# A two-layer decoder trunk: another order of the norm's steps in the convolution stage

### Which function is being tuned?

```python
def rms_norm(x, g):
    xf = x.astype(jnp.float32)
    y = xf * lax.rsqrt(jnp.mean(xf * xf, axis=-1, keepdims=True) + EPS)
    return (y * g.astype(jnp.float32)).astype(x.dtype)

def conv_mixer(h, prev, w_conv_in, conv_w, w_conv_out):
    T = h.shape[1]
    b, c, xi = jnp.split(h @ w_conv_in, 3, axis=-1)
    u = c * xi
    up = jnp.concatenate([prev.astype(u.dtype), u], axis=1)
    v = conv_w[0] * up[:, 0:T] + conv_w[1] * up[:, 1:T + 1] + conv_w[2] * up[:, 2:T + 2]
    y = (b * v) @ w_conv_out
    return y, up[:, -CONV_STATE:]
```

### What was edited?

In the list CONV, for t = 2 and 3, the norm sums of tile t + 1 and its root stand ahead of unit (0, t), where the sums stood inside that unit, behind its second product, and the root behind the unit. For t = 1 the sums stay inside the unit, now behind its first product. The squares of planes 0 to 3 of tile t + 2 come behind unit (0, t) instead of behind its taps, those of planes 4 to 7 behind unit (1, t). On VectorE the order is the same as before: unit, scales 0 to 3, taps, unit, scales 4 to 7, taps.

```diff
--- before.py
+++ after.py
@@ -163,18 +163,21 @@
         ("unit", 1, 0, 1), ("root", 1), ("scale", 1, 0, 8), ("taps", 1, 0), ("square", 2, 0, 8)]
 for _t in range(1, NTL):
     _next = _t + 1 if _t < NTL - 1 else None
-    CONV.append(("unit", 0, _t, _next))
-    if _next:
-        CONV += [("root", _next), ("scale", _next, 0, 4)]
-    CONV.append(("taps", 0, _t))
+    if _next and _t > 1:
+        CONV += [("sum", _next), ("root", _next)]
+    CONV.append(("unit", 0, _t, _next if _t == 1 else None))
+    if _next and _t == 1:
+        CONV.append(("root", _next))
     if _t < NTL - 2:
         CONV.append(("square", _t + 2, 0, 4))
-    CONV.append(("unit", 1, _t, None))
+    if _next:
+        CONV.append(("scale", _next, 0, 4))
+    CONV += [("taps", 0, _t), ("unit", 1, _t, None)]
+    if _t < NTL - 2:
+        CONV.append(("square", _t + 2, 4, 8))
     if _next:
         CONV.append(("scale", _next, 4, 8))
     CONV.append(("taps", 1, _t))
-    if _t < NTL - 2:
-        CONV.append(("square", _t + 2, 4, 8))
     if _t == 1:
         CONV.append(("consts",))
     if _t == 2:
@@ -525,7 +528,7 @@
                     mm = e.matmul(ps[:, b3[which], 0:n], lhsT=w[:, k, :], rhs=H[:, k, c0:c1],
                                   start=k == 0, stop=k == NCH - 1)
                 mm.then_inc(*done("cin_ps", m, ti, which))
-                if which == 1 and inside is not None:
+                if which == (1 if ti == 0 else 0) and inside is not None:
                     norm_sums(0, inside)
 
         def project_add(kind, ready, src, tiles, key, npl, ti, ms, ws, between=None):
```

### Where does the old version spend its time?

One profiled execution on the slowest core, in us unless ns is written; L12 is line 12 of the kernel. 1 busy time (PEld: TensorE's weight loads), 2 busy tenths in 40 slices (PEclk: granted clock), 3 DMA queues, 4 the chain that ended last, 5 costly groups with the idle time before them and its releaser, 6 DMA issues.

```text
span 1417.1 us, 27424 instructions; the slowest of 8 cores (1414.1 to 1417.1 us)
## 1 busy us (share of the span) xinstructions
PE 1372.9 (97%) x8774; PEld 812.6 (57%) x8774; DVE 864.2 (61%) x1611; ACT 619.7 (44%) x1246; POOL 365.4 (26%) x457
## 2 busy tenths in 40 slices
PE   5899999999999999999999999999999999999997
PEld 1345555666666666666656444456666666666655
DVE  2766566776655554455577457778665665456655
ACT  3522223435215540255445678863521552045565
POOL 1000001033044412333101222213315430335115
PEclk9999999999999999999999999999999999999999
DMA  8459334031232232223624998863122222222235
GB/s 198 128 66 149 45 46 61 12 50 23 38 45 31 38 50 34 31 39 51 67 27 65 142 136 134 135 98 60 24 40 44 38 46 47 38 31 44 38 79 190
DMA packets 62825, 94.16 MB, mean 66 GB/s; under 512 B 15680, under 2 KB 31680, under 8 KB 62656
## 3 DMA queue, kind: packets, MB, share of 16 engines
q0 software_dynamic: 45696, 68.86, 33.5%
q1 hardware_dynamic: 16992, 23.54, 6.9%
HBM read 148.96 MB, written 14.30 MB: 115 GB/s over the span
## 4 chain that ended last, share of the span: by engine, by line
PE 90%; DVE 3%; issue 2%; DMA 2%; ACT 2%; SPq 0%; POOL 0%; DVEq 0%; ACTq 0%; POOLq 0%
PE ps L615 36%; PE ps L542 26%; PE ps L525 11%; PE ps L747 8%; PE ps L566 4%; DMA X<-xT 1%; DVE H L1126 1%; PE ps L809 1%; PE ps L774 1%; PE ps L814 1%; PE ps L503 1%; PE ps L715 1%; DMA WR<-wp 0%; PE ps L499 0%; DVE HF L1126 0%
## 5 line engine op out<-in xcount | busy, mean ns | idle before, releaser
L542 PE MATMUL ps<-SB,WR 128*128 128x374 bf16 (+7 forms) x2496 | 389.2, 317 | 0.7 <-DVE X L1126 0.7
L542 PEld LDWEIGHTS ps<-SB,WR 128*128 128x128 bf16 x2496 | 240.0, 97 | 146.9 <-issue 1.2
L1182 DVE TENSOR_TENSOR X<-X,ps 128x374 f32<-128x374 f32 (+7 forms) x336 | 177.7, 532 | 157.1 <-PE ps L542 157.1
L615 PE MATMUL ps<-HF,WF 128*128 128x352 f16 (+2 forms) x1440 | 241.1, 316 | 0.1
L1514 POOL DMA_DIRECT2D WR<-wp x170 | 90.4, 533 | 557.1 <-PE ps L615 196.4
L952 ACT ACTIVATE G<-ps 128x352 f32<-128x352 f32 (+2 forms) x180 | 84.5, 473 | 281.5 <-PE ps L615 253.4
L525 PE MATMUL ps<-H,WR 128*128 128x448 bf16 (+1 forms) x960 | 192.0, 358 | 8.8 <-DVE H L1126 8.4
L1214 DVE TENSOR_TENSOR G<-G,ps 128x352 f32<-128x352 f32 (+2 forms) x180 | 90.9, 530 | 165.1 <-PE ps L615 111.6
L615 PEld LDWEIGHTS ps<-HF,WF 128*128 128x128 f16 x1440 | 139.3, 97 | 82.6 <-issue 1.0
L615 PE MATMUL ps<-HS,WS 128*128 128x352 f16 (+2 forms) x960 | 158.1, 317 | 0.1
L525 PEld LDWEIGHTS ps<-H,WR 128*128 128x128 bf16 x960 | 93.6, 98 | 106.2 <-issue 22.3
(11 more groups left out here) (123 smaller groups left out, 1465.5 us busy)
## 6 DMA issues: line engine op xcount, KB each, us to landing
WR<-wp POOLq DMA_DIRECT2D x154, 256.0 KB, 5.4
WF<-wp POOLq DMA_DIRECT2D x80, 256.0 KB, 4.8
X<-xT SPq DMA_DIRECT2D x8, 448.0 KB, 12.0
X<-xT SPq DMA_DIRECT2D x4, 896.0 KB, 17.2
Bscr<-REP SPq DMA_DIRECT2D x1, 3072.0 KB, 36.4
WR<-wp POOLq DMA_DIRECT2D x16, 192.0 KB, 4.3
WA<-wp POOLq DMA_DIRECT2D x8, 256.0 KB, 7.7
X<-xT SPq DMA_DIRECT2D x8, 225.0 KB, 8.4
```

The lines of the kernel that those rows point to most:

```text
L542: mm = e.matmul(ps[:, b, 0:n], lhsT=w[:, k, :], rhs=src[:, k, c0:c1], start=k == 0, stop=k == npl - 1)
L615: mm = e.matmul(ps[:, b, 0:n], lhsT=lhs[:, k, :], rhs=rhs[:, k, :], start=first and k == 0, stop=k == 3, skip_group_check=not first)
L1182: e.tensor_tensor(out=X[:, m, c0:c1], in0=X[:, m, c0:c1], in1=ps[:, bank[(kind,) + key + (m, ti)], 0:c1 - c0], op=ALU.add).then_inc(*done( ...
```

### What were the times without the change?

| | us |
|---|---|
| median of 3 executions | 1421.08 |
| lowest, highest | 1419.15, 1561.9 |
| the profiled execution's own time | 1418.63 |
| its span, slowest core (core 5) | 1417.1 |
| TensorE busy | 1372.9 (97%) |
| VectorE busy | 864.2 (61%) |
| ScalarE busy | 619.7 (44%) |
| TensorE busy in 40:60 and 60:80 us | 18.54 and 17.53 |
| TensorE busy in each 20 us from 80 to 200 us | 20.00 |

### What happened to the run time?

New time over old: 1.0028, so close to no change.

The changed kernel is slower. Its median is 1423.64 us (lowest 1422.23) against 1420.52 us for the kernel before in the same series. The ratio is 1.0028, 95% interval 1.0018 to 1.0037: about 4 us by the ratio, 3.1 by the two medians, well within 2% but clear of the noise. The profiled execution took 1425.41 us, its slowest core (core 7) 1423.9.

The account below looks back on a forecast made before the run. TensorE waiting at tile heads for VectorE, in a latency loop through the root, was taken as the bound from 52 to 79 us; 2.9 won less 1.5 for banks is 1.4 us, giving 1418.9 us, range 1415.5 to 1422.0.

Parts of the forecast that it names:

- a loop through a late root: Tiles 2 to 4: scales wait 2.09 us for a root whose sums stand 16 matmuls behind the head; 1.9 us per tile.
- the period that was reckoned for VectorE alone: VectorE's work per token tile, eight scales, two pairs of taps, four products and gaps: about 10.6 us against 12.48.
- the last scales of tiles 2, 3 and 4 end at 53.6, 64.3 and 76.1 us: VectorE, tiles 2 to 4: with the loop broken, scales end then instead of at 54.0, 66.5 and 79.0 us.
- the bank rotation: Heads of tiles 3 and 4: all eight matmuls wait for the root's bank, 1.5 us back; tile 4 stretches to 11.8.
- the order wins 2.9 us: Convolution stage: sums ahead of the unit make the last scale of tile 4 end 2.9 us earlier.
- what is won or lost in this stage moves the end by as much: Behind the stage TensorE fills everything, 97% busy, so the 1.4 us come off at an unchanged end of the stage.
- The other side: Strongest contrary case: bank wait and later first product of tile 1 eat all the gain and more, 1422 us.
- a later first product of tile 1: Tile 1: its first product comes later; with the bank wait it was to eat the whole gain in the contrary case.

### Why was the prediction wrong?

Forecast was a gain of 1.4 us, 1418.9 us; measured were 1423.6 us, about 4 us slower than the kernel before.

**The main cause.** Two waits that the new order puts on the chain of the convolution stage cost more than the order gains. (1) The sinks are a 16-element input that ScalarE copies once, in the step "consts". That copy waits for a 0.1 KB transfer issued behind all of X, and the root of tile 3 now stands directly behind it: 6.25 us of idle ScalarE on the slowest core, the root's Ln at 58.87 us with its sums done at 53.5. With only that transfer issued earlier the kernel took 0.9998 of the kernel before, where the unaltered change beside it took 1.0025: 3.8 us. (2) The first unit of tiles 3 and 4, whose eight first matmuls are the head of the tile, needs the PSUM bank that holds its own tile's root until the eighth scale: 2.4 us of idle TensorE at the head of tile 4, and half clock behind it on some cores. With only the banks handed out in another order, so that this unit gets a free one, the kernel took 0.9985 of the kernel before, and with both waits gone 0.9960. So the new order of the norm is worth 5.7 us (interval 3.4 to 7.8), and the two waits take back 9 to 10.

**That TensorE waits for VectorE's planes at the heads of tiles 2, 3 and 4, in a loop through a late root: right.** With both waits removed TensorE runs from tile 2 into tile 3 without a pause, and the last scales of tiles 3 and 4 end 10.6 us apart (64.29 and 74.89 us on the slowest core), the period that was reckoned for VectorE alone, where the kernel before has 12.5.

**That the last scales of tiles 2, 3 and 4 end at 53.6, 64.3 and 76.1 us: this step failed.** On the slowest core they ended at 54.1, 68.7 and 82.9. The step took for granted that ScalarE is free when the sums of tile 3 are done. ScalarE follows one list of steps, and the step between, the copy of the sinks, was passed over, though the waits of the kernel before listed it, with 0.3 us on the core that was read; on other cores of that profile it was up to 3.3 us. With the sinks' transfer issued early the scales of tiles 3 and 4 ended at 63.9 and 75.7 us on the slowest core, as reckoned, and the kernel took 0.9998 of the kernel before (0.9987 to 1.0009). That interval holds the forecast gain of 1.4 us (0.9990), so this one overlooked wait is enough to explain why the forecast missed.

**That the bank rotation makes all eight matmuls of a head wait and gives back 1.5 us: right mechanism, cost too small.** The wait was found where it was forecast, at the heads of tiles 3 and 4. In the forecast's own terms the bank cost 1.5 us, and 1.2 more inside the 76.1, where it stretches tile 4 from 10.6 to 11.8 us: 2.7. The stretch was found (11.9 us with the sinks early). Measured for the whole: with the copy moved out of the way, the kernel with the banks freed as well took 0.9960 instead of 0.9995, so 5.0 us. The term left out the clock. A wait of 2.4 us with no matmul inside it brought the clock to half on five cores of eight, which cost 1.7 us over the 96 matmuls behind it on the core compared. In the changed kernel, together with the late root, waits of 3.4 and 2.4 us brought it down twice on the slowest core, and the 48 matmuls of tile 3 took 11.77 us instead of 9.24. In the kernel before the same head was a trickle of gaps of 0.24 to 0.51 us, and the clock stayed full. No run changed the clock alone, so its share is read from these matmuls and not tested by itself.

**That the order wins 2.9 us: too small as well.** With the bank's stretch taken out the same reckoning gives 4.1 us (the last scale at 74.9 instead of 79.0, and it was measured at 74.89), and the kernel gained 5.7. That the run with the sinks early came within 1.1 us of the forecast is in part luck: a gain and a cost that were both put too low nearly cancel. (The sum itself is 0.2 us off: 1.4 less than the mean of 1419.2 and 1421.1 is 1418.7.)

**That what is won or lost in this stage moves the end by as much: right within 0.5 us, but for one run.** The start of the first output projection on the slowest core of the profiled execution was 223.7 us in the kernel before. It came 7.1 us later in the changed kernel, whose profiled execution was 6.8 us longer; 0.1 earlier with the sinks' transfer early (kernel 0.3 faster by the ratio); 2.6 earlier with the banks freed (2.1 faster); and 4.0 earlier with both waits removed, where the kernel was 5.7 us faster. Where the rest of 1.7 us in that last run comes from was not pursued and stays open; it lies within its interval.

**The other side** was named as 1422 us, from the bank wait and a later first product of tile 1. The bank wait was in it. The first product was not, as far as is seen: with both waits gone the order of tile 1 is the same, and the kernel is the fastest of all.

What stays open besides: why the sinks land later in one execution than in another (16.3 to 18.5 us from issue on the cores of the kernel before, 16.4 to 19.6 in the changed one), and why a wait of the same length costs the clock on one core and not on its neighbour.

### What carries over to other kernels?

When a step is moved forward in a list that an in-order engine follows, read what now stands directly ahead of it, on every core and not on the slowest alone: an off-chain instruction with a wait of its own becomes part of the chain the moment something urgent follows it. A small load that urgent work will stand behind belongs ahead of the large ones in its queue. When a buffer rotation is in program order, moving one user moves every later one to another buffer; list who held each buffer before, and prefer many short gaps on TensorE to one long one, because the long one may cost the clock too.

### What did the runs show of the hardware?

- Idle stretches of TensorE and its clock. With the copy of the sinks moved behind tile 3, a stretch of 2.37 us ahead of tile 4 took the granted clock to 0.50 on five cores of one execution and not on the other three, which had the same stretch; 96 matmuls behind it took 20.02 us or 18.34. In the changed kernel a stretch of 3.39 us did it. Stretches of 0.95 to 1.11 us ahead of tile 3 left the clock full on all eight cores, and so did single stretches of 1.0 to 2.61 us ahead of sum 4, on seven cores, in the run with the banks handed out ahead. Gaps of 0.24 to 0.51 us with a matmul between each two left it full too. So the length of the stretch alone did not decide it: 2.37 us lost the clock where 2.61 us did not.
- A transfer of 0.1 KB took 16.3 to 19.6 us from issue to landing behind 20 large ones on one queue, and 5.8 to 7.4 us when it was issued behind the first tile's loads only.
